# A mixture-of-experts encoder step on one NeuronCore: TensorE's single loop of rounds written out nine times, once for each staying expert

## The chip, the core and the metric

The kernel runs on one core of a Trainium2 chip. The engines of that core (TensorE, here PE; VectorE, DVE; ScalarE, ACT; GpSimd, POOL; SyncE, SP) run their own programs and meet only at semaphores. The metric is the device time of one execution in microseconds (us). Of the kernel before, three timed runs gave 1327.75, 1330.5 and 1331.37 us; the median is 1330.5 us.

## The reference, cut to what matters

One encoder layer is computed for 320 tokens (256 prompt frames and 64 sample frames) of width 1024: a combined projection, banded attention beside a convolution module, an output projection and a LayerNorm, and then a mixture of 32 experts of which each token takes 4. The last stage is what the change touches:

```python
logits = (x @ w_router + b_router)
top_val, top_idx = lax.top_k(logits, 4)
gate = jax.nn.softmax(top_val, axis=-1)
...
gt = jnp.minimum(xe @ w_gate[e] + b_gate[e], 7.0)
up = jnp.clip(xe @ w_up[e] + b_up[e], -7.0, 7.0)
h = gt * jax.nn.sigmoid(1.702 * gt) * (up + 1.0)
y = h @ w_down[e] + b_down[e]        # per expert e, on the tokens that chose it
...
x <- LayerNorm(alpha * x + sum over a token's experts of gate * y)
```

Each expert has three matrices of 1024 x 1024 in f32 (4 MB each, 12 MB an expert), so the stage reads 32 x 12 MB of weights, whatever the tokens choose.

## The kernel before, in words

The mixing sublayer fills about the first 400 us. A router follows, and a plan is made on the chip: experts are ordered by their token counts, and each expert's tokens are cut into blocks of 32 slots.

The expert stage works in 23 rounds. On chip there are two sets of weight buffers: set 0 (`WG[0]`, `WU[0]`, `WD[0]`) holds a staying expert, set 1 a passing one. There are 9 staying experts; the lists `STAY` and `ROUNDS` (lines 37 and 38) say which place in the order of counts each has, and for how many rounds it stays: 1, 2, 4, 1, 3, 6, 3, 1 and 2, 23 in all. `START` (line 42) has the first round of each. In a round TensorE works through the staying expert's blocks that fall to this round and then through all blocks of the passing expert. In the measured data there are 58 blocks, 2 to 4 in a round. The text calls the rounds of one staying expert a group: group 7 is round 20, group 8 (the last) rounds 21 and 22.

For a block TensorE issues: the gate product (`gate_or_up`, lines 1367 to 1382, its matmuls on L1375), one third of adding an earlier block's result to the tokens (`combine`, L1390), the up product (L1375), another third, the gathering of a later block's tokens (L1363), a broadcast (L1432), the last third (L1392), and the down product (L1441). The weight matrices are waited for in halves, at the first and fifth chunk of eight: semaphores `wg0_0`, `wg0_1` and so on, `wd1_1` being the second half of the passing expert's down matrix.

SyncE issues all weight loads. For every round from the second on, `expert` (lines 381 to 387) waits until the first and second half of a buffer have been used (`gate_half`, `gate_done` and the like) and issues a load of 2 MB for each half; the loads of the staying set are written out for each group there (lines 389 to 396). The loads lie in one queue and are served in that order by the core's 16 DMA engines.

TensorE's stage before is one loop over the 23 rounds (line 1407), with one word of a table for each round:

```python
word = pe.value_load(tbl3[0:1, bass.ds(q, 1)], ...)
held = (word >> 16) * 16
first = word & 255
second = first + ((word >> 8) & 15)
starts = [first, second, second + ((word >> 12) & 15)]
```

`first` is the round's first block, `second` the first of the passing expert; `held` is what the staying set's load semaphores must have reached: 16 times the number of the group, counted from 1. `tbl3` gets that number from `stay_f` (line 489), added on line 947. Two inner loops follow, par 0 over the staying expert's blocks and par 1 over the passing one's (line 1415), and each has its own copy of the block's code. So the loop holds two copies of a block, used 23 rounds long.

Of the kernel before, what the change touches and what calls it, by code (L numbers as in the profile page):

```python
# [14 lines left out]
P = 128  # L15
D = 1024
KC = D // P
NP_, NS_ = 256, 64
T = NP_ + NS_
# [9 lines left out]
E = 32  # L29
# [5 lines left out]
Q = P // SLOTS  # L35
MAXB = T // SLOTS
STAY = [0, 9, 2, 7, 4, 1, 3, 5, 6]
ROUNDS = [1, 2, 4, 1, 3, 6, 3, 1, 2]
PASS = [31, 23, 11, 17, 26, 27, 12, 13, 28, 18, 8, 19, 30, 25, 16, 29, 14, 22, 21, 10, 15, 24, 20]
NR = len(PASS)  # L40
NV = 2 * NR
START = [sum(ROUNDS[:j]) for j in range(len(STAY) + 1)]
# [11 lines left out]
def encoder_step(nc, x_prompt, x_sample, cache_k, cache_v, state_conv, w_in, b_in, rel_bias, w_att_o,  # L54
# [22 lines left out]
    with ctx:  # L77
# [5 lines left out]
        PS = ctx.enter_context(nc.psum_tensor("PS", [P, 8, 512], F32))  # L83
# [25 lines left out]
        WG, WU, WD = (wbuf[2], wbuf[0]), (wbuf[1], wbuf[5]), (wbuf[4], wbuf[3])  # L109
# [57 lines left out]
        hT = view(M0 + 512, KC, SLOTS)  # L167
# [8 lines left out]
        rankT = SB[low, M0 + 1344:M0 + 1504].bitcast(F16)  # L176
# [4 lines left out]
        tbl3 = SB[96:97, M0 + 1696:M0 + 1720].bitcast(I32)  # L181
        sel = view(M0 + 2208, 3, SLOTS)
        hot = view16(M0 + 2304, BF16, 2, rows=96)
        hot16 = SB[low, M0 + 2305:M0 + 2306].bitcast(F16)
# [35 lines left out]
        stay_f = view(R0 + 2496, NR, rows=1)  # L220
        one_r = view(R0 + 752, NV, rows=1)
        starts = view(R0 + 800, NV + 2, rows=1)
# [16 lines left out]
        def sem(name):  # L239
            if name not in sems:  # L240
                sems[name] = ctx.enter_context(nc.semaphore(name))
            return sems[name]
# [178 lines left out]
        def _(pool):  # L421
            n = [0]
# [60 lines left out]
            for j, place in enumerate(STAY):  # L483
                for k in range(ROUNDS[j]):
                    v = 2 * (START[j] + k)
                    pool.memset(above_at[:, v:v + 1], float(place)).then_inc(sem("plan_set"), 1)
                    pool.memset(above_at[:, v + 1:v + 2], float(PASS[START[j] + k])).then_inc(sem("plan_set"), 1)
                    pool.memset(less[:, v:v + 1], float(1 - ROUNDS[j] if k == 0 else -64)).then_inc(sem("plan_set"), 1)
                    pool.memset(stay_f[:, START[j] + k:START[j] + k + 1], float(65536 * (j + 1))).then_inc(sem("plan_set"), 1)
                    if k > 0:  # L490
                        pool.memset(later[:, v:v + 1], float(k - ROUNDS[j])).then_inc(sem("plan_set"), 1)
                        pool.memset(nth[:, v:v + 1], float(k)).then_inc(sem("plan_set"), 1)
# [9 lines left out]
            with pool.Fori(0, NV) as k:  # L502
                first = pool.value_load(tbl[0:1, bass.ds(k, 1)], min_val=0, max_val=200)
# [3 lines left out]
                with pool.Fori(0, blocks) as b:  # L507
                    i = first + b
# [556 lines left out]
        def _(pe):  # L1065
# [6 lines left out]
            for tt, (t0, r) in enumerate(TT):  # L1072
                pe.wait_ge(sem(f"x{tt}_in"), 16)
                for c in range(KC):
                    ins = tr(PS[:, c, t0:t0 + r], xtok[0:r, tt, P * c:P * c + P])
# [21 lines left out]
            for c in range(KC):  # L1097
# [7 lines left out]
                for t in range(4):  # L1105
                    ins = pe.matmul(PS[:, t, 0:T], ring[0][:, c, P * t:P * t + P], xT[:, c, :], start=(c == 0), stop=(c == KC - 1))  # L1106
# [4 lines left out]
            for t in range(4):  # L1111
                for c in range(KC):
                    ins = pe.matmul(PS[:, 4 + t, 0:T], ring[1][:, c, P * t:P * t + P], xT[:, c, :], start=(c == 0), stop=(c == KC - 1))  # L1113
# [3 lines left out]
            for c in range(KC):  # L1117
                ins = tr(PS[:, 5, KW * c:KW * c + KW], dw_rows[:, P * c:P * c + P])
            ins.then_inc(sem("dw_mm"), 1)
            for c in range(KC):  # L1120
                ins = tr(PS[:, 6, HALO * c:HALO * c + HALO], st_rows[:, P * c:P * c + P])
# [5 lines left out]
            for h in range(2):  # L1127
                for c in range(4):
                    ins = tr(PS[:, 7 - 3 * h, P * c:P * c + P], ck_tok[:, P * (4 * h + c):P * (4 * h + c) + P])
# [122 lines left out]
            for t in range(KC):  # L1252
# [5 lines left out]
                for c in range(KC):  # L1258
                    ins = pe.matmul(PS[:, t % 4, 0:T], ring[s][:, c, P * (t % 4):P * (t % 4) + P], oT[:, c, :],  # L1259
                                    start=(c == 0), stop=(c == KC - 1))  # L1260
# [84 lines left out]
            for tt, (t0, r) in enumerate(TT):  # L1345
                ins = tr(PS[0:E, 5, t0:t0 + r], rank[0:r, tt, :])
# [10 lines left out]
            def gather(sel):  # L1357

                for tt in range(3):
                    for q in range(Q):  # L1360
                        k = slice(256 * (q % 2), 256 * (q % 2) + 256)
                        r = slice(0, P) if tt < 2 else slice(64 * (q // 2), 64 * (q // 2) + 64)
                        ins = pe.matmul(PS[32 * q:32 * q + 32, 3, 0:256], sel[r, tt, :], x_part(tt, q // 2)[:, k],  # L1363
                                        start=(tt == 0), stop=(tt == 2))
                ins.then_inc(sem("gath_mm"), 1)

            def gate_or_up(bank, buf, loaded, count, which, half, done, hot_count=None):

                for c in range(KC):
                    if c % 4 == 0:  # L1370
                        pe.wait_ge(sem(f"{loaded}_{c // 4}"), count)
                    if c == 4 and hot_count is not None:
                        pe.wait_ge(sem("hot_ready"), hot_count)
                    for q in range(Q):
                        ins = pe.matmul(PS[32 * q:32 * q + 32, bank, 0:256], xg[:, c, :],  # L1375
                                        buf[:, c, 256 * q:256 * q + 256], start=(c == 0), stop=False)
                    if c == KC // 2 - 1:
                        ins.then_inc(sem(half), 1)
                for q in range(Q):
                    ins = pe.matmul(PS[32 * q:32 * q + 32, bank, 0:256], hot[:, 0:1].broadcast_to([96, SLOTS]), bias[which][:, q, :],  # L1380
                                    start=False, stop=True)
                ins.then_inc(sem(done), 1)

            def combine(i, tt, bank=4):

                for h in range(2 if tt == 2 else 1):
                    for q in range(Q):
                        r = slice(32 * q, 32 * q + 32)
                        if tt < 2:
                            ins = pe.matmul(PS[:, bank + q, 0:256], scat[r, P * tt:P * tt + P], ysb[r, :], start=True, stop=True)  # L1390
                        else:
                            ins = pe.matmul(PS[64 * h:64 * h + 64, bank + q, 0:P], scat[r, NP_:T], ysb[r, P * h:P * h + P],  # L1392
                                            start=True, stop=True)
                ins.then_inc(sem("comb_mm"), 1)
# [9 lines left out]
            pe.wait_ge(sem("bias_ready"), 1)  # L1404
            pe.wait_ge(sem("bdown_in"), 64)
            pe.wait_ge(sem("rankT_ready"), 1)
            with pe.Fori(0, NR) as q:
                word = pe.value_load(tbl3[0:1, bass.ds(q, 1)], min_val=65536 + 256, max_val=65536 * len(STAY) + 65535)
                held = (word >> 16) * 16
                first = word & 255  # L1410
                second = first + ((word >> 8) & 15)
                starts = [first, second, second + ((word >> 12) & 15)]
                for par in range(2):
                    loaded = held if par == 0 else q * 16 + 16
                    with pe.Fori(starts[par], starts[par + 1]) as i:
                        pe.wait_ge(sem("xg_ready"), i + 1)
                        pe.wait_ge(sem("gsig"), i + 1)
                        pe.wait_ge(sem("scat_ready"), i + 1)
                        gate_or_up(0, WG[par], f"wg{par}", loaded, 0, "gate_half", "gate_done", i * 2 + 2)
                        pe.wait_ge(sem("y_sb"), i + 1)  # L1420
                        pe.wait_ge(sem("yadd"), i * 3 + 3)
                        pe.wait_ge(sem("first_scat"), 1)
                        combine(i, 0)
                        pe.wait_ge(sem("hT_ready"), i + 1)
                        gate_or_up(1, WU[par], f"wu{par}", loaded, 1, "up_half", "up_done")
                        pe.wait_ge(sem("yadd"), i * 3 + 4)
                        combine(i, 1)
                        pe.wait_ge(sem("sel_ready"), i + 3)
                        gather(sel)

                        pe.wait_ge(sem("gsig"), i + 2)
                        pe.matmul(PS[:, 0, 0:T], hot16[:, 0:1].broadcast_to([E, P]), rankT, start=True, stop=True).then_inc(sem("bc_mm"), 1)  # L1432
                        pe.wait_ge(sem("yadd"), i * 3 + 5)
                        combine(i, 2)

                        pe.wait_ge(sem("hT_ready"), i + 2)
                        for ck in range(KC):
                            if ck % 4 == 0:
                                pe.wait_ge(sem(f"wd{par}_{ck // 4}"), loaded)
                            for n in range(Q):  # L1440
                                ins = pe.matmul(PS[32 * n:32 * n + 32, 2, 256:512], hT[:, ck, :],  # L1441
                                                WD[par][:, ck, 256 * n:256 * n + 256], start=(ck == 0), stop=(ck == KC - 1))
                            if ck == KC // 2 - 1:
                                ins.then_inc(sem("down_half"), 1)
                        ins.then_inc(sem("down_done"), 1)

            total = pe.value_load(tbl[0:1, NV:NV + 1], min_val=1, max_val=200)
            pe.wait_ge(sem("y_sb"), total + 1)
# [36 lines left out]
```

## Time and profile before

| | us |
|---|---|
| median of three timed runs | 1330.5 |
| the profiled execution, its own time | 1325.82 |
| its span, first to last instruction | 1324.1 |
| PE busy (matmul) | 1251.1 |
| PE busy (weight load) | 721.2 |
| DVE busy | 615.5 |
| ACT busy | 202.4 |
| POOL busy | 139.6 |

The span was 1324.1 us, so 1.7 us of the execution lie outside it. Matmuls and weight loads of TensorE overlap, and both are busy through most of the span. Most of the 459.72 MB that the DMA engines moved are expert weights, and they move at one even rate from about 416 us to 1300 us. Which of the two ends a stretch of the expert stage is read from who waits for whom there.

### The profile page before, as it was taken

How to read it: one execution, taken by the hardware profiler on the slowest of the kernel's cores; microseconds unless marked ns; L12 is line 12 of the kernel's file. 1: busy time of each engine (PE TensorE's matmuls, PEld its weight loads, DVE VectorE, ACT ScalarE, POOL GpSimd, SP SyncE). 2: the span in 40 equal slices, each digit the busy share in tenths (PEclk: the TensorE clock that was granted, in tenths of full speed). 3: DMA queues.
4: the chain of work that ended last, by engine and by line, in shares of the span. 5: the costliest groups of instructions: out<-in, count | busy, mean ns of one | idle time of the engine just before them, and what ended most of it. 6: DMA issues, size and time to landing. Idle time of an engine off the chain costs nothing.

```text
span 1324.1 us, 41944 instructions
## 1 busy us (share of the span) xinstructions
PE 1251.1 (94%) x16748; PEld 721.2 (54%) x16749; DVE 615.5 (46%) x1156; ACT 202.4 (15%) x379; POOL 139.6 (11%) x461
## 2 busy tenths in 40 slices
PE   8999999999998989799999999999999799999994
PEld 6777676476645545345555555555555345555552
DVE  0359995473236333244344434443444244344436
ACT  1111112343011101011111111111111111111111
POOL 2920000000001100010101110111001001110110
PEclk9999999999999999899999999999999999999997
DMA  9233334652898999999999999999999999999995
GB/s 311 96 117 126 127 127 148 165 172 104 323 411 319 429 428 429 429 428 429 428 429 428 430 429 428 430 428 429 428 429 428 430 428 429 430 428 428 428 429 201
DMA packets 69652, 459.72 MB, mean 347 GB/s; under 512 B 18284, under 2 KB 22108, under 8 KB 45017
## 3 DMA queue, kind: packets, MB, share of 16 engines
q1 hardware_dynamic: 69336, 459.03, 84.6%
q10 hardware_dynamic: 289, 0.33, 0.1%
q8 instruction: 16, 0.26, 0.1%
q14 instruction: 11, 0.09, 0.0%
HBM read 455.14 MB, written 4.73 MB: 347 GB/s over the span
## 4 chain that ended last, share of the span: by engine, by line
PE 83%; DMA 12%; DVE 2%; issue 2%; ACT 1%; POOLq 0%; POOL 0%; another core or an unknown queue 0%; ACTq 0%; DVEq 0%
PE PS L1375 26%; PE PS L1441 14%; PE PS L1087 13%; DMA SB<-in_w_down_dram 12%; PE PS L1363 6%; PE PS L1390 5%; PE PS L1259 3%; PE PS L1192 3%; PE PS L1147 2%; PE PS L1269 2%; PE PS L1392 1%; PE PS L1106 1%; PE PS L1113 1%; PE PS L1432 1%; PE PS L1068 1%
## 5 line engine op out<-in xcount | busy, mean ns | idle before, releaser
L1375 PE MATMUL PS<-SB 128*32 128x256 f32 x7424 | 432.7, 385 | 38.0 <-issue 15.9
L1375 PEld LDWEIGHTS PS<-SB 128*32 128x32 f32 x7424 | 237.5, 111 | 217.5 <-issue 61.4
L1441 PE MATMUL PS<-SB 128*32 128x256 f32 x3712 | 213.6, 381 | 5.8 <-DMA SB<-in_w_down_dram 5.7
L976 DVE SCALAR_TENSOR_TENSOR SB<-PS,SB 128x1024 f32<-128x1024 f32 x176 | 193.6, 1100 | 7.3 <-PE PS L1390 3.1
L987 DVE TENSOR_SCALAR PS<-PS 128x256 f32<-128x256 f32 x58 | 25.1, 433 | 351.0 <-PE PS L1380 351.0
L1087 PE MATMUL PS<-SB 128*128 128x320 f32 x640 | 172.8, 433 | 1.3 <-ACT SB L577 1.3
L1441 PEld LDWEIGHTS PS<-SB 128*32 128x32 f32 x3712 | 114.1, 110 | 87.3 <-DVE SB L1002 9.9
L1087 PEld LDWEIGHTS PS<-SB 128*128 128x128 f32 x640 | 121.5, 190 | 51.8 <-issue 1.5
L733 DVE SCALAR_TENSOR_TENSOR SB<-SB 128x350 f32<-128x350 f32 x240 | 118.6, 580 | 0.0
L672 ACT COPY SB<-PS 128x256 f32<-128x256 f32 x58 | 21.6, 372 | 601.9 <-PE PS L1441 601.9
L1363 PE MATMUL PS<-SB 128*32 128x256 f32 (+1 forms) x1416 | 96.6, 386 | 0.0
L1390 PE MATMUL PS<-SB 32*128 32x256 f32 x944 | 84.0, 426 | 0.6 <-ACT SB L672 0.6
L994 DVE TENSOR_SCALAR PS<-PS 128x256 f32<-128x256 f32 x58 | 25.1, 432 | 124.1 <-PE PS L1380 124.1
L670 ACT ACT_TABLE_LOAD x58 | 74.4, 1283 | 5.0 <-DVE SB L947 4.0
L527 POOL CAST SB<-SB 96x1 bf16 x58 | 10.6, 183 | 593.8 <-PE PS L1432 593.6
L1363 PEld LDWEIGHTS PS<-SB 128*32 128x32 f32 (+1 forms) x1416 | 33.8, 107 | 53.7 <-issue 43.5
L1390 PEld LDWEIGHTS PS<-SB 32*128 32x128 f32 x944 | 37.0, 183 | 38.3 <-issue 38.3
L670 ACT ACTIVATE SB<-PS 128x256 f32<-128x256 f32 x58 | 22.2, 384 | 170.6 <-DVE PS L987 170.6
L559 ACT ACTIVATE SB<-PS,SB 128x320 f32 x40 | 21.1, 527 | 142.5 <-PE PS L1087 142.5
L513 POOL TENSOR_TENSOR SB<-SB 128x96 f32<-128x96 f32 x58 | 20.4, 351 | 172.4 <-issue 165.3
L1192 PE MATMUL PS<-SB 128*128 128x320 f32 x128 | 37.8, 439 | 0.0
L989 DVE TENSOR_TENSOR SB<-SB,PS 128x256 f32<-128x256 f32 x58 | 24.5, 422 | 26.1 <-ACT SB L670 26.1
(237 smaller groups left out, 902.8 us busy)
## 6 DMA issues: line engine op xcount, KB each, us to landing
SB<-in_w_gate_dram SPq DMA_DIRECT2D x64, 2048.0 KB, 19.0
SB<-in_w_up_dram SPq DMA_DIRECT2D x64, 2048.0 KB, 24.7
SB<-in_w_down_dram SPq DMA_DIRECT2D x64, 2048.0 KB, 27.3
SB<-in_w_in_dram SPq DMA_DIRECT2D x13, 2048.0 KB, 8.0
SB<-in_w_pw_dram SPq DMA_DIRECT2D x2, 2048.0 KB, 8.5
SB<-in_w_att_o_dram SPq DMA_DIRECT2D x2, 2048.0 KB, 7.7
SB<-in_w_out_dram SPq DMA_DIRECT2D x2, 2048.0 KB, 9.7
SB<-in_w_in_dram SPq DMA_DIRECT2D x4, 512.0 KB, 9.6
```

The costliest lines, as they stand in the source:

```text
L670: act.activation(tin, PS[:, 0, 0:256], ACT.Sigmoid, scale=SW_ALPHA).then_inc(sem("sig"), 1)
L733: dve.scalar_tensor_tensor(yc[:, c, :], uext[:, c, bass.ds(k, CONVN)], dwT[:, c, bass.ds(k, 1)], yc[:, c, :], ALU.mult, ALU.add).then_inc( ...
L976: dve.scalar_tensor_tensor(y, ps, gcol[:, tt:tt + 1], y, ALU.mult, ALU.add).then_inc(sem("yadd"), 1)
L1087: ins = pe.matmul(PS[:, t, 0:T], ring[s][:, c, P * t:P * t + P], xT[:, c, :], start=(c == 0), stop=(c == KC - 1))
L1147: ins = pe.matmul(PS[:, 2 * s + tt, :], xT[:, c, t0:t0 + r], ring[s][:, c, :], start=(c == 0), stop=(c == KC - 1))
L1192: ins = pe.matmul(PS[:, 6 + j % 2, 0:T], ring[s][:, c, P * t:P * t + P], zc[:, c, :], start=(c == 0), stop=(c == KC - 1))
L1259: ins = pe.matmul(PS[:, t % 4, 0:T], ring[s][:, c, P * (t % 4):P * (t % 4) + P], oT[:, c, :], start=(c == 0), stop=(c == KC - 1))
L1269: ins = pe.matmul(PS[:, 2 * tt + s, :], mixo[:, c, P * tt:P * tt + P], ring[s][:, c, :], start=(c == 0), stop=(c == KC - 1))
L1363: ins = pe.matmul(PS[32 * q:32 * q + 32, 3, 0:256], sel[r, tt, :], x_part(tt, q // 2)[:, k], start=(tt == 0), stop=(tt == 2))
L1375: ins = pe.matmul(PS[32 * q:32 * q + 32, bank, 0:256], xg[:, c, :], buf[:, c, 256 * q:256 * q + 256], start=(c == 0), stop=False)
L1390: ins = pe.matmul(PS[:, bank + q, 0:256], scat[r, P * tt:P * tt + P], ysb[r, :], start=True, stop=True)
L1441: ins = pe.matmul(PS[32 * n:32 * n + 32, 2, 256:512], hT[:, ck, :], WD[par][:, ck, 256 * n:256 * n + 256], start=(ck == 0), stop=(ck == KC ...
```

## The change

TensorE's loop of rounds becomes nine loops, one for each group, in the program one behind the other. The block's code becomes a function `group`, called twice in each, so the program holds 18 copies of a block in place of two. The count for the staying set's load semaphores is then a constant (`16 * (j + 1)`); the one for the passing set stays `q * 16 + 16`, a register in groups of several rounds. The word of the table no longer carries the group's number (`stay_f` is 0.0), and the third bound is `second + (word >> 12)`. What a block computes, the order of the blocks, the loads and the other engines' programs are the same.

```diff
-                    pool.memset(stay_f[:, START[j] + k:START[j] + k + 1], float(65536 * (j + 1))).then_inc(sem("plan_set"), 1)
+                    pool.memset(stay_f[:, START[j] + k:START[j] + k + 1], 0.0).then_inc(sem("plan_set"), 1)
...
-            with pe.Fori(0, NR) as q:
-                word = pe.value_load(tbl3[0:1, bass.ds(q, 1)], min_val=65536 + 256, max_val=65536 * len(STAY) + 65535)
-                held = (word >> 16) * 16
-                first = word & 255
-                second = first + ((word >> 8) & 15)
-                starts = [first, second, second + ((word >> 12) & 15)]
-                for par in range(2):
-                    loaded = held if par == 0 else q * 16 + 16
-                    with pe.Fori(starts[par], starts[par + 1]) as i:
-                        pe.wait_ge(sem("xg_ready"), i + 1)
...
+            def group(par, i, loaded):
+
+                pe.wait_ge(sem("xg_ready"), i + 1)
+                pe.wait_ge(sem("gsig"), i + 1)
+                pe.wait_ge(sem("scat_ready"), i + 1)
+                gate_or_up(0, WG[par], f"wg{par}", loaded, 0, "gate_half", "gate_done", i * 2 + 2)
...
+            for j in range(len(STAY)):
+                with pe.Fori(START[j], START[j + 1]) as q:
+                    word = pe.value_load(tbl3[0:1, bass.ds(q, 1)], min_val=256, max_val=65535)
+                    first = word & 255
+                    second = first + ((word >> 8) & 15)
+                    with pe.Fori(first, second) as i:
+                        group(0, i, 16 * (j + 1))
+                    with pe.Fori(second, second + (word >> 12)) as i:
+                        group(1, i, q * 16 + 16)
```

The head of the rounds on PE in the kernel before, from the start of a round to the first gate matmul of the staying expert's block (ISA and REGISTER_ALU rows are control instructions; the brackets name the semaphores waited for):

```order
L1407 ISA
L1408 TENSOR_LOAD SB
L1408 ISA x2
L1415 REGISTER_ALU
L1415 UNCONDITIONAL_BRANCH
L1415 ISA
L1371 ISA [waits scat_ready,gsig,xg_ready]
L1375 MATMUL PS<-SB 32x256 [waits wg0_0]
```

The same place in the changed kernel, in the group of rounds 1 and 2:

```order
L1441 ISA
L1442 TENSOR_LOAD SB
L1442 ISA x2
L1445 REGISTER_ALU
L1445 UNCONDITIONAL_BRANCH
L1445 ISA
L1375 MATMUL PS<-SB 32x256 [waits scat_ready,wg0_0,gsig,xg_ready]
```

The table is still read once a round; the control instruction of L1371, which worked out the staying set's count, is no longer there, and the waits stand in front of the matmul.

The end of the round on PE in the kernel before, from the last down matmuls of the passing expert to what stands behind the loop (L1447 reads the number of blocks for the last additions):

```order
L1441 MATMUL PS<-SB 32x256 x15
L1415 ISA
L1415 REGISTER_ALU x2
L1415 COMPARE_AND_BRANCH
L1407 REGISTER_ALU
L1407 COMPARE_AND_BRANCH
L1447 TENSOR_LOAD SB
```

And in the changed kernel, from the last down matmuls of the first group to the table read of the second:

```order
L1434 MATMUL PS<-SB 32x256 x15
L1447 ISA
L1447 COMPARE_AND_BRANCH
L1441 REGISTER_ALU
L1441 COMPARE_AND_BRANCH
L1441 UNCONDITIONAL_BRANCH
L1441 ISA
L1442 TENSOR_LOAD SB
```

Two register instructions are gone at the end of each passing block, and behind a group's loop stands new code, that of the next group, where before there was a jump back into the same code or the end of the stage.

## Rows read from the trace of the kernel before

**Rows 1.** The page: busy time and share of the span; DMA in 40 slices; queue q8
```profile
PE 1251.1 (94%) x16748; PEld 721.2 (54%) x16749; DVE 615.5 (46%) x1156; ACT 202.4 (15%) x379; POOL 139.6 (11%) x461
...
DMA  9233334652898999999999999999999999999995
...
q8 instruction: 16, 0.26, 0.1%
```
**Rows 2.** DMA queues from 446 to 1300 us: packets, MB, share of 16 engines
```profile
DMA packets 25148, 365.88 MB, mean 428 GB/s; under 512 B 2794, under 2 KB 2794, under 8 KB 2823
...
q1 hardware_dynamic: 25145, 365.85, 100.6%
q14 instruction: 3, 0.02, 0.0%
```
**Rows 3.** L250, the weight loads: issue to landing
```profile
DMA to landing us min/median/max: 7.3/26.3/55.3
```
**Rows 4.** PE's waits from 440 to 1096 us: waited for, us in total, times, longest
```profile
PE PS L1375 <- issue: 11.3, 16, 0.7
PE PS L1375 <- DMA SB<-in_w_up_dram: 10.4, 5, 2.9
PE PS L1375 <- DMA SB<-in_w_gate_dram: 9.4, 4, 3.0
PE PS L1441 <- DMA SB<-in_w_down_dram: 4.8, 3, 1.8
```
**Rows 5.** PE's waits from 1096 to 1305 us
```profile
PE PS L1375 <- issue: 3.5, 5, 0.7
PE PS L1441 <- DMA SB<-in_w_down_dram: 0.9, 2, 0.5
```
**Rows 6.** Timeline, PE at round starts and end: start, us, operation, count [idle <-releaser]
```profile
1272.98 1.93 PE L1441 MATMUL PS<-SB 128*32 128x256 f32 x32 [0.45 <-DMA SB<-in_w_down_dram]
...
1275.59 3.66 PE L1375 MATMUL PS<-SB 128*32 128x256 f32 x64 [0.67 <-issue]
...
1286.49 3.66 PE L1441 MATMUL PS<-SB 128*32 128x256 f32 x64
...
1300.84 3.66 PE L1441 MATMUL PS<-SB 128*32 128x256 f32 x64
```
**Rows 7.** Windows at the end: busy of each engine, clock, DMA share, GB/s
```profile
1300.00:1302.00 2.00, 2.00 (x49) 1.06 (x45) 1.79 (x5) 0.00 (x0) 0.00 (x0) 1.00 0.97 389
1302.00:1304.00 2.00, 2.00 (x44) 1.23 (x40) 0.63 (x2) 0.00 (x0) 0.00 (x0) 1.00 1.15 207
```
**Rows 8.** PE's sequencer at L1407, L1408, L1415, L1371: ns min/median/max, first and last start
```profile
L1407 PEldq COMPARE_BRANCH  x23: 73/223/238, 444.3 to 1303.6; - x23
...
L1408 PEldq TENSOR_LOAD <-SB x23: 302/307/497, 412.6 to 1274.4; - x23
...
L1415 PEldq ALU_OP  x185: 36/36/47, 413.5 to 1303.3; - x185
...
L1371 PEldq FUSED_REGOPS  x58: 37/62/85, 413.9 to 1289.7; - x58
```
**Rows 9.** DMA queues from 412 to 446 us
```profile
q8 instruction: 4, 0.07, 0.7%
```
**Rows 10.** DMA queues from 424 to 446 us
```profile
DMA packets 633, 9.31 MB, mean 423 GB/s; under 512 B 65, under 2 KB 65, under 8 KB 65
...
q8 instruction: 3, 0.05, 0.8%
```
**Rows 11.** Timeline from 404 to 448 us, PE's first blocks and SyncE's first load
```profile
414.00 1.93 PE L1375 MATMUL PS<-SB 128*32 128x256 f32 x32 [1.04 <-issue]
...
416.15 4.42 SPq L250 DMA_DIRECT2D SB<-in_w_gate_dram  x2
...
427.18 3.66 PE L1441 MATMUL PS<-SB 128*32 128x256 f32 x64
...
441.54 3.66 PE L1441 MATMUL PS<-SB 128*32 128x256 f32 x64
```

More of the change, by code:

```diff
@@ L1406, in _ @@
             pe.wait_ge(sem("rankT_ready"), 1)
-            with pe.Fori(0, NR) as q:
-                word = pe.value_load(tbl3[0:1, bass.ds(q, 1)], min_val=65536 + 256, max_val=65536 * len(STAY) + 65535)
-                held = (word >> 16) * 16
-                first = word & 255
-                second = first + ((word >> 8) & 15)
-                starts = [first, second, second + ((word >> 12) & 15)]
-                for par in range(2):
-                    loaded = held if par == 0 else q * 16 + 16
-                    with pe.Fori(starts[par], starts[par + 1]) as i:
-                        pe.wait_ge(sem("xg_ready"), i + 1)
[L1417 to L1445, printed above, removed]
@@ new lines, in group @@
+            def group(par, i, loaded):
[3 more added lines that the diff above has]
+                gate_or_up(0, WG[par], f"wg{par}", loaded, 0, "gate_half", "gate_done", i * 2 + 2)
+                pe.wait_ge(sem("y_sb"), i + 1)
+                pe.wait_ge(sem("yadd"), i * 3 + 3)
+                pe.wait_ge(sem("first_scat"), 1)
+                combine(i, 0)
+                pe.wait_ge(sem("hT_ready"), i + 1)
+                gate_or_up(1, WU[par], f"wu{par}", loaded, 1, "up_half", "up_done")
+                pe.wait_ge(sem("yadd"), i * 3 + 4)
+                combine(i, 1)
+                pe.wait_ge(sem("sel_ready"), i + 3)
+                gather(sel)
+                pe.wait_ge(sem("gsig"), i + 2)
+                pe.matmul(PS[:, 0, 0:T], hot16[:, 0:1].broadcast_to([E, P]), rankT, start=True, stop=True).then_inc(sem("bc_mm"), 1)
+                pe.wait_ge(sem("yadd"), i * 3 + 5)
+                combine(i, 2)
+                pe.wait_ge(sem("hT_ready"), i + 2)
+                for ck in range(KC):
+                    if ck % 4 == 0:
+                        pe.wait_ge(sem(f"wd{par}_{ck // 4}"), loaded)
+                    for n in range(Q):
+                        ins = pe.matmul(PS[32 * n:32 * n + 32, 2, 256:512], hT[:, ck, :],
+                                        WD[par][:, ck, 256 * n:256 * n + 256], start=(ck == 0), stop=(ck == KC - 1))
+                    if ck == KC // 2 - 1:
+                        ins.then_inc(sem("down_half"), 1)
+                ins.then_inc(sem("down_done"), 1)
```

## The prediction, on record before the run

> **What bounds the kernel now.** I read the page first, then the stretch of the expert stage in four views: the DMA queues, TensorE's waits, the timeline at its end, and the sequencer's own instructions. The page alone misleads: PE is busy for 94% of the span and its DMA row shows 9 in nearly every slice from the eleventh on [rows 1]. Both look full, and a share of busy time does not say which of them sets the pace.
>
> The DMA queues do. From 446 to 1300 us the weights' queue takes 100.6% of the sixteen engines and moves 365.85 MB, 428 GB/s in the mean [rows 2]. A load lands a median 26.3 us after its issue, never under 7.3 us [rows 3], while one load of 2 MB takes 2.097 MB / 428 GB/s = 4.9 us: there is always at least another load queued ahead. So a load that SyncE issues a little earlier or later only waits longer or shorter in the queue, and lands at the same time. TensorE, in turn, waits for weights 10.4 + 9.4 + 4.8 = 24.6 us before 1096 us [rows 4] and only 0.9 us after it [rows 5]. It is slower than the loads in some rounds and faster in others, and each wait for a weight half puts it back on the loads' clock.
>
> The last such wait ends at 1272.98 us, in the last block of round 21 [rows 6]. From there to the last down product TensorE runs without a wait except 0.67 us at the start of round 22 [rows 6], so the end is that landing plus fixed work. The last half of weights is needed half way through the product that starts at 1300.84, at 1300.84 + 1.83 = 1302.67 us; the DMA rate holds 389 GB/s to 1302 and falls to 207 after it [rows 7]. Part of what is still moving then are the final LayerNorm's rows, so the last half lands somewhere from 1300 to 1302.6 us. The end is tied twice to the end of the load queue, with 0 to 2.7 us to spare the second time.
>
> **What the change takes away.** At the end of a passing block two register instructions go, and at the head of a round L1371's control instruction. Such instructions last 36 and 62 ns [rows 8]; in the head, two to four others stand between the first ALU_OP, 413.5 us, and L1371's first, 413.9, so they start 0.1 to 0.15 us apart, and I take 0.1 us of sequencer time for each of the two. L1371's is replaced by a bare wait of about its length, so I count nothing for it. The gap at a round's start, 11.3 us in 16 and 3.5 us in 5, 0.70 us each [rows 4, 5], should be about 0.5 us. What is late next there is the table read (307 ns) and the branch back (223 ns), which stay. Bounds for a gap: 2 x 36 ns = 0.07 us and the whole 0.70 us. Over 21 gaps 4.2 us come out of TensorE's work, and 20 of those gaps lie ahead of the wait at 1272.98 us: there the DMA queue takes them back, as longer waits for weights. What counts is the last gap, 0.2 us, and that only if the last half of weights has landed by then.
>
> At the first round a control instruction goes too, so the first gate matmul, 414.00 us, comes about 0.1 us earlier, and the first load of the full stretch, at 416.15 us, is released by that gate's first half [rows 11]: the whole load stream may start 0.1 us earlier. The other edits (a memset with another constant, one shift less in the word's decoding) are off that path: the plan is made under the mixing sublayer, and the decoding is one control instruction before and after.
>
> **What it adds.** Sixteen more copies of a block. Code is fetched by DMA, and the trace shows the price. While TensorE goes through its two copies for the first time, from 412 to 446 us, queue q8 brings 4 of its 16 packets of instructions [rows 1, 9]; from 446 to 1300 us, while it repeats them, it brings none [rows 2]. So the two copies stay on chip once they have been fetched, jumps back included, and q8 is TensorE's. Eight more groups need 8 x 4 = 32 packets (I take 33, for the odd piece), all now in the stretch where DMA is full.
>
> Does TensorE wait for them? In the first pass one block's down product starts at 427.18 us and the next one's at 441.54, 14.36 us later [rows 11]; at the end of the stage the distance is 1300.84 - 1286.49 = 14.35 us [rows 6]. With three fetches under full DMA load the first pass costs nothing visible, so I take 0 for it. The lower bound is 0 too: nothing is gained from fetching. The upper bound is that each packet's time shows, as in the third rival.
>
> What do they cost the loads? From 424 to 446 us three packets take 0.8% of sixteen engines [rows 10]: 0.008 x 16 x 22 us / 3 = 0.94 us of one engine each. That engine does not move weights meanwhile, and since its queue never runs dry it does not catch up; a weight half has landed when all sixteen engines have done their part. Spread evenly, 33 x 0.94 / 16 = 1.94 us. The rate gives another size: 423 in place of 428 GB/s over those 22 us [rows 2, 10] is 0.26 us of all engines for three packets, or 33 x 0.086 = 2.8 us. As the slowest engine decides, one packet more than its share adds up to 0.9 us to the first figure. I take 2.6 us, between the two. Ends: 0 (the packets fill gaps between two loads' descriptors, which the 100.6% does not exclude) and 7.8 us (below).
>
> The Trainium skill's page "Runtime: NRT & Kernel Launch", section "Instruction fetch mechanics", says that an engine streams its code in 16 KiB blocks while it runs and that the cost of crossing a block is mostly hidden. The trace agrees for TensorE (no gap in the first pass), but not for the DMA engines, which pay 0.94 us a packet; by the page alone the sum would be -0.3 us.
>
> **Sum.** Load stream: -0.1 + 2.6 = +2.5 us at the wait of 1272.98. Behind it the last gap, -0.2 us. That makes +2.3 us on the profiled execution's own time of 1325.82 us (span 1324.1 and 1.7 outside it): 1328.1 us. That execution lay 4.7 us under the median of the timed runs, 1330.5; on the median the sum is 1332.8, so 1333 us. A difference of 0.3%, 4 us, is about what a measurement of this kernel can tell from none.
>
> **Rivals.**
> *The fetches fall on few engines (slower).* Place: one DMA engine's queue between 446 and 1300 us. If the packets go to four engines and not to sixteen, each carries 33 / 4 = 8 of them: 33 x 0.94 / 4 = 7.8 us late, less 0.3, so 1330.5 + 7.5 = 1338 us. It decides from about five packets on one engine (5 x 0.94 = 4.7 us). For it: the trace does not name the engine of a packet. Against: three packets in 22 us lowered the mean rate about as an even load does. Chance 0.17.
>
> *TensorE is what sets the pace (faster).* Then the gaps count: 21 x 0.2 = 4.2 us less, 1326 us; with the whole gaps gone 14.8 us, 1316 us. For it: PE's 94%. Against: the 100.6% of the DMA engines [rows 2]. The Trainium skill, in the same page and section, says that a taken branch out of the fetched window makes the engine wait for code, and that kernels are therefore better written out. By that rule the jumps back should have cost something in the loop before, and less now; rows 2 show that nothing was fetched again in 854 us, and the branch back costs 223 ns [rows 8]. Chance 0.07.
>
> *TensorE waits for new code (slower).* If each fetch shows as 0.94 us, the 24.6 us of waits before 1096 us hide those of groups 1 to 6. Groups 7 and 8, behind 1096 us, have 8.4 x 0.94 = 7.9 us and only 0.9 us of waits and 4 x 0.2 us of shorter gaps to cover them: +6.2 us, 1337 us. If code is also lost between the rounds of a group, the five last rounds pay 5 x 4 x 0.94 = 18.8 - 1.7 = 17 us, 1348 us. Against: the first pass and the missing refetches above. Chance 0.10.
>
> **How the numbers follow.** The forecast, 1333 us, has 0.66; its own range is 1329 to 1336, and most of it lies within 0.3%. The two slower rivals lie beyond it nearly always. Faster by over 0.3%: the second rival and a little noise, 0.06. Slower by over 0.3%: 0.15 + 0.09 of the rivals and 0.07 of the forecast's upper end, 0.31. Within 0.3%: 0.63. The range goes from 1327, where the load stream loses nothing and the measurement lies low, to 1340, which takes in the crowded engines and the smaller form of the waits for code.
>
> **What the profile after would show.** Right: q8 with 48 or 49 packets in place of 16, 32 or so of them between 446 and 1300 us; round gaps of about 0.5 us, 20 or 21 of them; more waiting of PE for weights, some 28 us in all; the last down product some 2 us later than 1300.84. Wrong: DMA under 98% in that stretch (then TensorE holds it up), idle time of PE marked issue inside blocks or over 0.7 us at a group's start (waits for code), or a last product at or before 1300 us (packets cost nothing).

## The result and the profile after

The changed kernel took 1335.12 us in the median of 8 runs (1333.11 to 1338.11), the kernel before 1327.87 us in 8 runs beside it: ratio 1.0058, 95% interval 1.0047 to 1.0068. It is slower by 7.3 us. The time lies in the range that was given, on the side that had 0.31; the forecast itself, +2.3 us, is a third of the difference. That 1333 us stands only 2 us from 1335.12 is in part luck: it was counted from a median of 1330.5 us for the kernel before, and that kernel took 1327.87 us in the runs beside it.

The profiled execution of the changed kernel took 1335.08 us, 9.26 us more than that of the kernel before. Its first gate matmul comes at 416.25 us, not 414.00 [rows 11]. Those 2.25 us arise ahead of the stage, where the instructions are the same but for one constant; this start varies (in a run of the single loop further down it comes at 417.94 us), and I do not put it down to the change. From that matmul to the end of the last down product the kernel before takes 1304.50 - 414.00 = 890.50 us [rows 6, 11], the changed one 1313.71 - 416.25 = 897.46 us: the stage is 6.96 us longer, about what the medians show. From here on that length is compared.

The page and the DMA queues from 446 to 1300 us of the changed kernel answer to [rows 1, 2]. The page first:

```profile
PE 1255.9 (94%) x16748; PEld 729.4 (55%) x16749; DVE 616.7 (46%) x1156; ACT 202.7 (15%) x379; POOL 139.6 (10%) x461
...
DMA  9333334652998999999999999999999999999994
...
q8 instruction: 49, 0.80, 0.2%
```

The queues of the stretch (packets, MB, share of sixteen engines):

```profile
q1 hardware_dynamic: 25034, 364.62, 100.4%
q8 instruction: 34, 0.56, 0.3%
q14 instruction: 3, 0.02, 0.0%
```

Apart from q8's line the page looks as before: the engines are as busy. The queues show the change. q8 has 33 packets more (49 in place of 16), and 34 lie in this stretch where there was none: those 33, and one that the kernel before fetched at 1306.42 us, behind the stage. And the weights' queue moves 365.85 - 364.62 = 1.23 MB less in the same 854 us.

TensorE's waits in the changed kernel, from 440 to 1096 us (answering to [rows 4]; waited for, us in total, times, longest; L1434 is the down product here, L1441 before) and then from 1096 to 1316 us ([rows 5]):

```profile
PE PS L1434 <- DMA SB<-in_w_down_dram: 11.4, 6, 3.0
PE PS L1375 <- DMA SB<-in_w_up_dram: 9.7, 5, 2.2
PE PS L1375 <- DMA SB<-in_w_gate_dram: 8.8, 4, 3.0
PE PS L1375 <- issue: 8.2, 15, 0.8
```

```profile
PE PS L1434 <- DMA SB<-in_w_down_dram: 3.8, 4, 1.7
PE PS L1375 <- issue: 2.6, 5, 0.6
```

Waits for weights rise from 25.5 to 33.7 us, the gaps marked issue fall from 14.8 us in 21 to 10.8 in 20. TensorE does its own part faster, by 0.16 us a gap or some 3.4 us in 21, and waits 8.2 us longer for the loads. At the end ([rows 6]; start, us, operation [idle <-releaser]):

```profile
1280.88 1.93 PE L1434 MATMUL PS<-SB 128*32 128x256 f32 x32 [0.44 <-DMA SB<-in_w_down_dram]
1283.39 3.66 PE L1375 MATMUL PS<-SB 128*32 128x256 f32 x64 [0.57 <-issue]
...
1308.64 1.93 PE L1434 MATMUL PS<-SB 128*32 128x256 f32 x32
1311.78 1.93 PE L1434 MATMUL PS<-SB 128*32 128x256 f32 x32 [1.20 <-DMA SB<-in_w_down_dram]
```

The last half of weights, which was in time before, is now waited for by 1.20 us: the landing of the last load sets the end. How the load queue runs out shows why. Windows at the end of the changed kernel (busy of each engine, clock, DMA share, GB/s):

```profile
1303.00:1304.00 1.00, 1.00 (x24) 0.63 (x20) 1.00 (x1) 0.00 (x0) 0.00 (x0) 1.00 0.93 385
1304.00:1305.00 1.00, 1.00 (x28) 0.60 (x20) 0.06 (x1) 0.00 (x0) 0.00 (x0) 1.00 1.15 402
1305.00:1306.00 1.00, 1.00 (x24) 0.51 (x20) 0.10 (x1) 0.00 (x0) 0.00 (x0) 1.00 1.02 227
1306.00:1307.00 1.00, 1.00 (x20) 0.50 (x20) 0.89 (x3) 0.00 (x0) 0.00 (x0) 1.00 0.55 174
1307.00:1308.00 1.00, 1.00 (x20) 0.18 (x12) 1.00 (x2) 0.00 (x0) 0.00 (x0) 1.00 0.57 235
1308.00:1309.00 1.00, 1.00 (x29) 0.60 (x29) 0.93 (x4) 0.00 (x0) 0.00 (x0) 1.00 0.53 212
1309.00:1310.00 1.00, 1.00 (x28) 0.57 (x23) 0.79 (x3) 0.00 (x0) 0.00 (x0) 1.00 0.82 230
1310.00:1311.00 1.00, 0.58 (x12) 0.09 (x4) 0.51 (x1) 0.00 (x0) 0.00 (x0) 1.00 0.40 139
1311.00:1312.00 1.00, 0.22 (x4) 0.16 (x8) 0.00 (x0) 0.00 (x0) 0.00 (x0) 1.00 0.51 201
```

And the same of the kernel before, whose last product starts at 1300.84 us:

```profile
1302.00:1303.00 1.00, 1.00 (x24) 0.59 (x20) 0.63 (x2) 0.00 (x0) 0.00 (x0) 1.00 1.10 263
1303.00:1304.00 1.00, 1.00 (x24) 0.63 (x20) 0.00 (x0) 0.00 (x0) 0.00 (x0) 1.00 1.21 152
1304.00:1305.00 1.00, 0.50 (x12) 0.02 (x3) 0.00 (x0) 0.41 (x2) 0.00 (x0) 1.00 1.07 164
1305.00:1306.00 1.00, 0.93 (x16) 0.74 (x16) 0.15 (x1) 1.00 (x1) 0.00 (x0) 1.00 0.60 107
```

The reader should look at the DMA share, the number before the rate. Before, it is about 1 to 1305 us and then falls. After, it stands near a half from 1306 to 1309 us (0.53 to 0.57) and then swings around it. The packets of the trace say why. A weight packet has 16 KB; before, sixteen of them are under way at a time until 1299 us, and the last one ends at 1301.82 us, so all engines finish within about 3 us. After, sixteen are under way until about 1301.7 us; by 1304.3 us they have fallen to eight, stay there until 1308.5, and the last one ends at 1311.19 us. So half of the engines finish some 7 us after the others, and TensorE waits for the weights that they bring.

### The profile page after: what moved, and what is told of

Same layout as the page of the kernel before. It is cut to its first block, busy times and chain, and to the rows that moved or that the text cites. A ratio compares the mean times of both kernels' runs of the same rounds, so it can differ in the third digit from the quotient of the medians.

```text
span 1333.3 us, 41895 instructions
## 1 busy us (share of the span) xinstructions
PE 1255.9 (94%) x16748; PEld 729.4 (55%) x16749; DVE 616.7 (46%) x1156; ACT 202.7 (15%) x379; POOL 139.6 (10%) x461
## 4 chain that ended last, share of the span: by engine, by line
PE 75%; DMA 21%; DVE 2%; issue 1%; ACT 1%; POOLq 0%; POOL 0%; another core or an unknown queue 0%; ACTq 0%; DVEq 0%
PE PS L1375 22%; DMA SB<-in_w_down_dram 21%; PE PS L1087 13%; PE PS L1434 12%; PE PS L1363 5%; PE PS L1390 4%; PE PS L1259 3%; PE PS L1192 3%; PE PS L1147 2%; PE PS L1269 2%; PE PS L1106 1%; PE PS L1113 1%; PE PS L1392 1%; PE PS L1068 1%; PE PS L1425 1%
## 5 line engine op out<-in xcount | busy, mean ns | idle before, releaser
L1375 PEld LDWEIGHTS PS<-SB 128*32 128x32 f32 x7424 | 243.9, 111 | 206.1 <-issue 58.5
L1434 PE MATMUL PS<-SB 128*32 128x256 f32 x3712 | 216.2, 383 | 15.5 <-DMA SB<-in_w_down_dram 15.2
L1434 PEld LDWEIGHTS PS<-SB 128*32 128x32 f32 x3712 | 114.4, 110 | 99.2 <-DMA SB<-in_w_down_dram 20.8
L1363 PEld LDWEIGHTS PS<-SB 128*32 128x32 f32 (+1 forms) x1416 | 33.7, 107 | 53.8 <-issue 43.5
```

## The experiments

Theory A: each packet of code holds up one of eight DMA engines by about 1.45 us, these eight in turn, and the slowest engine sets the end. It was formed after the result. The 1.45 us came from following each engine in the trace of the changed kernel: it ends its part of a load of 2 MB with a packet of 4 bytes, every 4.90 us, and after a fetch one engine's next such packet is 1.2 to 1.55 us late and stays late. The trace does not name the engine of a packet; which packets belong together is told from their times. Rivals: the nine loops' waits or word are at fault (B), or TensorE waits for new code (D).

**regs9**: nine loops, but the staying set's count from the word, as before.

```diff
-                    word = pe.value_load(tbl3[0:1, bass.ds(q, 1)], min_val=256, max_val=65535)
+                    word = pe.value_load(tbl3[0:1, bass.ds(q, 1)], min_val=65536 + 256, max_val=65536 * len(STAY) + 65535)
+                    held = (word >> 16) * 16
...
-                        group(0, i, 16 * (j + 1))
-                    with pe.Fori(second, second + (word >> 12)) as i:
+                        group(0, i, held)
+                    with pe.Fori(second, second + ((word >> 12) & 15)) as i:
```

(and `stay_f` as in the kernel before)

> The nine loops of the changed kernel, but the staying set's count read from the table's word again (the kernel before's plan and word): the same 18 copies of a block, register waits. Theory A (each fetch of code delays one of eight DMA engines by about 1.45 us, in turn, and the slowest engine sets the end): 49 packets on queue q8 as in the changed kernel, and the same time within 2 us, 7 us over the kernel before. Theory B (the constant waits, or the shorter word, are at fault): 1328 to 1330 us, the time of the kernel before. The gaps at a round's start: 0.1 us longer or the same.

Measured: 1334.26 us, ratio 1.0062 (1.0045 to 1.0079) to the kernel before. Its waits from 440 us to the end hold

```profile
PE PS L1375 <- issue: 14.8, 21, 0.8
```

that is 0.70 us a gap, the old length, with 34 packets on q8 from 450 to 1300 us. So the loss comes with the copies and not with the constants, and B is out; and the shorter gaps do not come with the nine loops. They come with the shorter word and the constant count: the two register instructions at the end of a passing block and L1371's are back in this kernel together, and no run parts them.

**loops3, loops5, loops23**: the same code in three, five and twenty-three pieces. The first two keep the word as before; the last has a constant for each round.

```diff
-            for j in range(len(STAY)):
-                with pe.Fori(START[j], START[j + 1]) as q:
+            for lo, hi in ((0, 7), (7, 17), (17, 23)):
+                with pe.Fori(lo, hi) as q:
```

(loops5: `((0, 3), (3, 8), (8, 11), (11, 20), (20, 23))`; loops23: `for q in range(START[j], START[j + 1]):`)

> Three loops in place of nine (rounds 0 to 6, 7 to 16, 17 to 22), six copies of a block, register waits. Two more pairs of copies, so about 8 packets of code more than before in the full stretch. Theory A: 8 x 1.45 / 8 = 1.5 us over the kernel before, ratio 1.001. If the packets go evenly to sixteen engines: 0.7 us. If the loss has nothing to do with the amount of code but with leaving the single loop: 7 us, ratio 1.005.

> Five loops (rounds 0 to 2, 3 to 7, 8 to 10, 11 to 19 but split at 17 not made: bounds 0, 3, 8, 11, 20, 23 by groups), ten copies of a block, register waits. Four more pairs, some 17 packets more. Theory A: 17 x 1.45 / 8 = 3.1 us over the kernel before, ratio 1.0023. Evenly on sixteen engines: 1.5 us. Not by the amount of code: 7 us.

> Every round written out: 46 copies of a block, no loop over rounds, constant waits for both sets. 22 more pairs than before, some 90 packets of code more in the full stretch. Theory A: 90 x 1.45 / 8 = 16 us over the kernel before, ratio 1.012, with the DMA queues still at 100% from 446 to 1300 us. Evenly on sixteen engines, mean loss alone: 90 x 1.36 / 16 = 7.7 us. If the loss of the changed kernel comes from waits for the set constants: no more than 7 us. If TensorE waits for new code: idle PE marked issue at the starts of rounds above 0.8 us.

Measured: loops3 1328.56 us, ratio 1.0014 (1.0005 to 1.0023); loops5 1331.49 us, 1.0039 (1.0023 to 1.0054); loops23 1345.21 us, 1.0138 (1.0123 to 1.0154); the kernel before 1327.47 us beside them. The medians are 1.1, 4.0 and 17.7 us over it, where theory A had 1.5, 3.1 and 16. loops3 speaks against a loss of 7 us from leaving the single loop; loops5's interval, 3.0 to 7.2 us, leaves theory A and that rival standing; loops23 is clear of both rivals (7.7 and 7 us). The queues from 450 to 1300 us, first of loops5, then of loops23:

```profile
q1 hardware_dynamic: 24956, 363.52, 100.5%
q8 instruction: 17, 0.28, 0.1%
```

```profile
q1 hardware_dynamic: 24627, 358.64, 99.7%
q8 instruction: 88, 1.44, 0.7%
```

The lengths of the stage in the profiled executions, by packets of code in that stretch:

```
kernel    q8 packets   first gate   end of last   stage     over
          450-1300 us  matmul, us   product, us   us        before, us
before        0         414.00       1304.50      890.50      -
loops3        9         415.44       1309.09      893.65     3.15
loops5       17         414.81       1309.07      894.26     3.76
regs9        34         416.95       1313.65      896.70     6.20
after        34         416.25       1313.71      897.46     6.96
loops23      88         416.44       1323.76      907.32    16.82
```

The stage grows with the packets: 6.96 / 34 = 0.20 us and 16.82 / 88 = 0.19 us for one. By the medians it is 6.8 / 34 (regs9), 7.3 / 34 and 17.7 / 88: 0.20 to 0.21 us.

What one packet costs its engine is read from packet lengths. In the changed kernel a packet of code lasts 1.07 us in the mean from 446 to 1280 us, a weight packet 0.61 us. The weight packet that starts within 0.05 us of its end, the next on the same engine, lasts 0.50 us longer than the others, behind each of the 33 packets of code there. Together that is 1.56 us of one engine, and regs9, loops3, loops5 and loops23 give the same within 0.01 us. At 0.19 to 0.21 us a packet, 1.56 us is shared by some eight engines (7.4 to 8.2); by eight, 34 packets are 6.6 us and 88 are 17.2.

That they are eight, in turn, is seen in the lengths of the packets of code themselves, in ns, in order of time (the changed kernel, from 604 to 1282 us, eight to a row):

```
1061  1100  1098  1086  1018  1016  1072  1078
1060  1107  1099  1087  1016  1018  1074  1068
1061  1108  1099  1086  1018  1016  1074  1069
1060  1100
```

A column agrees within 10 ns, neighbours in a row differ by up to 71; regs9 and loops5 repeat with the same period. In loops5 the packets are few enough to follow every engine from 442 to 1285 us. The late arrival of its 4-byte packets, summed (a constant rate of 4.896 us a load taken off):

```
engines that fall behind, us:  4.08  3.95  3.93  3.48  2.83  2.78  2.71  1.91
the other eight, us:           0.49  0.08 -0.07 -0.22 -0.25 -0.31 -0.34 -0.38
```

About half of the engines fall behind and the others do not. The sum, 24.7 us, does not depend on which packets are taken for one engine's. The split does: several engines' packets lie within 50 ns of each other, and another way of matching them puts nine engines in the first line. The eight are shown by the period above and by the eight weight packets under way at the end. Counted from the level of most of the second line, about -0.3 us, the first line is 28.1 us, near the 18 x 1.56 = 28.1 us of the packets of code from 442 us on; a part of it comes from three 8 KB packets on q14, which the kernel before has too. loops3's 3.15 us are more than its 9 packets explain at 0.2 us. Its profiled execution, 1330.39 us, lay 1.8 us over its median, and that of the kernel before, 1325.82, some 2 us under its own; the medians differ by 1.1 us. In loops23 the DMA share at the end tells the same as in the changed kernel (columns as above):

```profile
1312.00:1314.00 2.00, 2.00 (x44) 1.12 (x40) 1.55 (x3) 0.39 (x1) 0.00 (x0) 1.00 0.99 396
...
1316.00:1318.00 2.00, 2.00 (x32) 0.78 (x32) 1.88 (x3) 0.00 (x0) 0.00 (x0) 1.00 0.53 203
...
1322.00:1324.00 2.00, 1.76 (x32) 0.78 (x24) 0.00 (x0) 0.17 (x1) 0.00 (x0) 1.00 0.52 182
```

Its TensorE waits from 440 us to the end hold one wait marked issue, where every round is new code:

```profile
PE PS L1434 <- DMA SB<-in_w_down_dram: 26.9, 23, 2.9
...
PE PS L1375 <- issue: 0.2, 1, 0.2
```

In its 22 changes of round TensorE reads the table and goes into code it has not run before, and stands 0.2 us once. D shows nowhere here; what waits for weights might hide, the next pair takes away.

**light_before, light_after**: a quarter of each weight load of the second and later experts left out of either kernel, so that the stage's results are not those of the reference; only its time is read.

```diff
-                load_halves(sp, WG[par], weights(wg_v, e), f"wg{par}", ["gate_half", "gate_done"], used)
+                load_part(WG[par], weights(wg_v, e), f"wg{par}", ["gate_half", "gate_done"], used)
...
+                    sp.dma_start(buf[:, 4 * h:4 * h + 3, :], src[:, 4 * h:4 * h + 3, :]).then_inc(sem(f"{name}_{h}"), 16)
```

> The kernel before with a quarter of each weight load of the second and later experts left out (three of the four chunks of each half; the fourth stays what was there). It takes 25% off the DMA queues and leaves TensorE's work as it is, so TensorE should set the end: DMA share well under 1 from 446 us on, no waits for weights. From 414 us, 58 blocks of 14.36 us and 22 round starts of 0.9 us are 853 us, the end of the last product near 1271 us and the whole near 1294 to 1297 us.

> The same quarter of the loads left out of the changed kernel. Theory A (the fetches of code cost only DMA engine time): nothing of the 7 us is left, and the shorter round starts show: 22 x 0.17 = 3.7 us under the same kernel with one loop. Theory D (TensorE waits for new code, which the weights' waits hide partly): still slower than the one loop, by 6 us or more.

Measured beside each other: 1295.19 us (1293.32 to 1296.05, 4 runs) and 1291.91 us (1289.57 to 1293.34). All waits of TensorE on the loads are gone; what is left in the stage from 440 us on (L1381 is the gate product's line here), first with one loop, then with nine, each with its queue q8 from 450 to 1300 us:

```profile
PE PS L1381 <- issue: 15.6, 22, 0.8
```

```profile
q8 instruction: 1, 0.02, 0.0%
```

```profile
PE PS L1381 <- issue: 12.2, 22, 0.8
```

```profile
q8 instruction: 34, 0.56, 0.3%
```

The same 34 packets cost nothing once the DMA engines have time to spare (their share from 446 to 1260 us is 0.81), and the 3.4 us of shorter gaps appear in the time, -3.3 us (the stage alone, from the first gate matmul to the end of the last product, takes 1274.74 - 417.94 = 856.80 us with one loop and 1270.26 - 416.71 = 853.55 us with nine). D would have made the nine loops 6 us slower. That settles the bound: with the full loads the DMA queue sets the pace, and it turns the same gaps into longer waits.

No version better than the kernel before came out of these: with full loads what TensorE gains is taken back, and the single loop has the least code to fetch. A single loop with the cheaper third bound was not run.

## Why the prediction was right in its mechanism and wrong in its size

- *The load queue sets the pace; what TensorE gains goes into waits.* Right: 100.4% of the engines, waits for weights up by 8.2 us (33.7 in all, where some 28 were forecast), and light_before and light_after.
- *Gaps of about 0.5 us.* Right, 0.54 us (10.8 / 20). regs9 shows that they shorten with the word and the constant count, not with the nine loops; that the third bound's two instructions make up the whole, as the forecast had it, is not shown apart from L1371's.
- *33 packets more, 32 or so of them in the stretch.* Right: 33 and 34.
- *TensorE does not wait for new code.* Right: the gaps at the starts of groups 3, 4, 7 and 8 are 0.36 to 0.53 us, loops23 has one of 0.2 us, and light_after is no slower than light_before.
- *What the packets cost the loads, 2.6 us.* This step failed. It had 0.94 us an engine for each packet, spread evenly over sixteen engines, with up to one packet over. An engine loses 1.56 us, because the weight packet behind the code lasts longer too, and only eight carry code: 34 / 8 is four or five packets an engine, 6.2 to 7.8 us, 6.6 in the mean, against 6.96 measured in the stage. Eight engines at 0.94 us would have given 33 x 0.94 / 8 = 3.9 us; both sizes were too small. The mean loss was near the prediction's second figure: 1.23 MB / 428 GB/s = 2.9 us of all sixteen. Taking a mean for a sum whose result is set by the slowest engine was the mistake.
- *The rival with the fetches on few engines* is what happened, with eight engines where I had priced four. That its +7.5 us is so near the measured +7.3 is luck: half as many engines and 0.94 in place of 1.56 us nearly cancel. The argument against it, that the mean rate fell as an even load would make it, was worth nothing: a mean over sixteen engines falls equally whichever of them carry the packets.
- *The last half of weights has 0 to 2.7 us to spare.* Before, the last weight packet ended at 1301.82 us, 0.85 us ahead of the need at 1302.67; now that half is 1.20 us late (its last packet ends at 1311.19, and the matmuls go on at 1311.78): the landing of the slowest engine's part sets the end, as the sum assumed.
- *0.1 us earlier at the start* cannot be told from the 2.25 us by which the two executions differ there.

The Trainium skill's rule for fetches ("Runtime: NRT & Kernel Launch", section "Instruction fetch mechanics"), that their cost is mostly hidden, holds for TensorE in every run here (0.2 us of gaps with 88 packets in loops23), and fails for a kernel whose DMA engines are full: it gives -0.3 us, an estimate from this kernel's rows, and +7.3 were measured.

## What to carry to other kernels

Where the DMA queues are full, as here, code is traffic that costs time: count the packets of new code that fall into the full stretch, and price them on the engines that carry them, not on the mean of all. The single loop fetched nothing in 854 us; written out nine times it fetched 34 packets, which cost 7 us with full DMA queues and nothing with a quarter of the loads left out. No run here shows a gain from writing out alone: light_after's 3.3 us go with the shorter word and the constant count. Whether the DMA engines finish together is read from the DMA share at the end of the stretch: here a plateau at a half was half of the engines late.

## What the hardware showed that I had not expected

TensorE's code came over eight of the sixteen DMA engines, in turn (the period of eight in the packet lengths, and the eight weight packets under way at the end). A packet of 16 KB of code cost its engine 1.56 us of weights: the packet itself lasted 1.07 us in the full stretch (0.94 in [rows 10]), and the weight packet behind it 1.11 in place of 0.61 us. Why that one lasts longer stays open. A delay of one engine was not made good: in loops5 no code came between 895 and 1182 us, and the engines that were late at 905 us were as late, within 0.2 us, at 1178.
